# Prompt sparse attention: units of one head against units of four heads

## What was changed

The unit is now four heads of one query block (32 units), and all loops are written out. The scores are plain float32 with a contraction over 64 rows: the keys are held twice, on partitions 0 to 63 and 64 to 127, and the left part of a score row is made from the lower rows of the array, the right part from the upper ones. The masks are added in PSUM by matmuls with the identity in fp32r. Scores, maxima and exponentials go in rounds (one head, selected branch, or window and compressed branch), two rounds in PSUM at a time. POOL scales each row of probabilities by gate over sum before it is transposed. The transposed probabilities of four heads (512 columns) are the moving operand, and the values (64 columns) are stationary; even and odd key blocks collect in the two halves of PSUM's partitions, and a product with two stacked identities adds them. The result stays in SBUF, transposed, in the tile that later holds the residual; `split_mixed` takes the place of the store, the load and the transposes, and the residual is loaded at the start of the projection.

```diff
             @block.scalar
             def _(act):
+                act.dma_start(res, put).then_inc(got, 16)
...
-            def _(act):
-                act.dma_start(res, put).then_inc(got, 16)
             @block.sync
...
-def nsa_prompt(nc, tag, z, qk, cmask, causal, early, KP, VC, gates, ident, out):
+def nsa_prompt(nc, tag, z, qk, cmask, causal, early, KP, VC, gates, ident, oT):
...
+    EH = 4
+    UN = HC // EH
+    UNITS = PT * UN
+    RING, LEAD = 10, 4
+    RM, TM = 8, 4
     SELW, WINW = SEQ, (WT + 1) * P
+    CM = SELW + WINW
+    KTURNS, QTURNS = 2 * KVH * PT // 4, 6
+    ROUNDS = 2 * EH * UNITS
...
+    sel_n = lambda u: u // UN + 1
+    win_0 = lambda u: max(0, u // UN - WT)
+    win_n = lambda u: u // UN + 1 - win_0(u)
+    groups = lambda u: sel_n(u) + win_n(u) + 1
+    pairs = lambda u: (groups(u) + 1) // 2
+    lead = lambda u, g: min(ROUNDS, 2 * EH * (u + 1) + LEAD + (2 * EH * g + groups(u) - 1) // groups(u))
+    rounds = lambda u, g: range(lead(u, g - 1) if g else (lead(u - 1, groups(u - 1) - 1) if u else 0), lead(u, g))
...
+        kT = sb("kT", [P, 2, KVH, SEQ])
+        qrow, qrow2 = sb("qrow", [P, CQ]), sb("qrow2", [P, HC, 2, DC])
+        qT = sb("qT", [P, 2, HC, P])
+        qcT = sb("qcT", [P, 2, HC // 2, P])
+        identR, causalR, earlyR = (sb(n, [P, P], FR) for n in ("identR", "causalR", "earlyR"))
+        cmaskR = sb("cmaskR", [P, PT, DC], FR)
+        mx, nm, l, w = (sb(n, [P, RM, 3]) for n in ("mx", "nm", "l", "w"))
+        pT = sb("pT", [P, TM, EH, P])
+        I2 = sb("I2", [P, DC])
+        ohalf = sb("ohalf", [P, 2, EH, P])
+        psS, psP = pb("psS", [P, 2, 1024]), pb("psP", [P, 2, EH, P])
+        psO, psF = pb("psO", [P, EH, P]), pb("psF", [P, 2, P])
...
+                def score(r):
+                    n, b = r // 2, r % 2
+                    u, e = n // EH, n % EH
+                    i, kv = pos(u)
...
+                    if r >= 2:
+                        pe.wait_ge(exped, r - 1)
...
+                    def mask(x, c, n, m):
+                        M(S[:, c:c + n], identR[:], m, start=fresh[x], stop=False)
+                        fresh[x] = False
+                    mask(diag_bank, c1 - P, P, causalR[:])
+                    if comp and i >= WT:
+                        mask(0, c0, P, earlyR[:])
+                    if comp:
+                        mask(bank, ca, DC, cmaskR[:, i])
+                    ends = {}
+                    def part(x, c, n, q, keys_, shut):
+                        ends[x] = M(S[:, c:c + n], q, keys_, start=fresh[x], stop=shut and not (comp and bank == x))
+                        fresh[x] = False
+                    early_block = comp and i >= WT
+                    if early_block:
+                        part(0, c0, P, q_lo, keys(lo, 0, 1), False)
+                    if nb > na + 1:
+                        part(1, 512, (nb - na - 1) * P, q_up, keys(up, na, nb - 1), False)
+                    x = int(early_block)
+                    part(0, c0 + x * P, 512 - c0 - x * P, q_lo, keys(lo, x, na), True)
+                    if nb > 1:
+                        part(1, c1 - P, P, q_up, keys(up, nb - 1, nb), True)
+                    if comp:
+                        ends[bank] = M(S[:, ca:ca + NCMP_P], qcT[half, j, h // 2], KP[half, kv, 0:NCMP_P], start=False, stop=True)
+                    for x in ends:
+                        ends[x].then_inc(scored, 2 // len(ends))
...
+                def turn(u, g):
+                    t = group_turn(u, g)
+                    free_bank(t)
+                    for e in range(EH):
+                        row = p_[:, (EH * u + e) % RING]
+                        if g < sel_n(u):
+                            last = T(psP[:, t % 2, e], row[:, g * P:(g + 1) * P], ident)
...
+                        if g < sel_n(u):
+                            V, X = vrow[:, 0, g, d], pT[:, f % TM]
+                        elif g < groups(u) - 1:
+                            V, X = vrow[:, 1, win_0(u) + g - sel_n(u), d], pT[:, f % TM]
+                        else:
+                            V, X = VC[0:NCMP_P, DEC_B, d], pT[0:NCMP_P, f % TM]
+                        M(psO[half], V, X, start=g < 2, stop=g >= groups(u) - 2).then_inc(used, 1)
...
+                def finish(u):
+                    pe.wait_ge(o_copied, u + 1)
+                    if u:
+                        pe.wait_ge(f_copied, u)
+                    for e in range(2):
+                        M(psF[e * DC:(e + 1) * DC], I2[:], ohalf[:, u % 2, e::2], start=True, stop=True).then_inc(final, 1)
...
+                for u in range(UNITS):
+                    for g in range(groups(u)):
+                        for r in rounds(u, g):
+                            score(r)
+                        for m in queries(u, g):
+                            turn_queries(u // UN + 1, m, query_turn(u, m))
+                        if g == 0:
+                            pe.wait_ge(scaled, EH * (u + 1))
+                        turn(u, g)
+                        if g % 2 or g == groups(u) - 1:
+                            k = g // 2
                             if k:
+                                product(u, k - 1)
+                            elif u:
+                                product(u - 1, pairs(u - 1) - 1)
+                            if k == 1 and u:
+                                finish(u - 1)
...
+                def exps(r):
+                    n, b = r // 2, r % 2
+                    u, e = n // EH, n % EH
+                    act.wait_ge(max_ready, r + 1)
+                    if n >= RING and b == 0:
+                        v = (n - RING) // EH
+                        act.wait_ge(turned, group_turn(v, groups(v) - 1) + 1)
+                    c0, c1 = score_area(u, b)
+                    row, S, m = p_[:, n % RING], psS[:, r % 2], n % RM
+                    to = SELW if b else 0
+                    a.activation(row[:, to:to + c1 - c0], S[:, c0:c1], ACT.Exp, scale=SC, bias=nm[:, m, 1 + b:2 + b], accum_out=l[:, m, 1 + b:2 + b])
+                    if b:
+                        ca = comp_area(e)
+                        a.activation(row[:, CM:CM + NCMP_P], S[:, ca:ca + NCMP_P], ACT.Exp, scale=SC, bias=nm[:, m, 0:1], accum_out=l[:, m, 0:1])
+                    a.drain().then_inc(exped, 1)
...
+                    copy(oT[:, h2:h2 + 2, i * P:(i + 1) * P], psF[:]).then_inc(f_copied, 1)
...
+                def maxima(r):
+                    n, b = r // 2, r % 2
+                    u, e = n // EH, n % EH
+                    m = n % RM
+                    dve.wait_ge(scored, 2 * r + 2)
+                    c0, c1 = score_area(u, b)
+                    S = psS[:, r % 2]
+                    v.reduce_max(mx[:, m, 1 + b:2 + b], S[:, c0:c1], AX.X)
+                    if b:
+                        ca = comp_area(e)
+                        v.reduce_max(mx[:, m, 0:1], S[:, ca:ca + NCMP_P], AX.X)
...
+                    v.tensor_scalar_max(w[:, m], l[:, m], 1e-30)
+                    v.drain()
+                    v.reciprocal(w[:, m], w[:, m])
+                    v.drain()
+                    v.tensor_tensor(w[:, m], w[:, m], gates[:, i, h:h + 2], ALU.mult).then_inc(w_ready, 1)
...
+                    v.tensor_copy(ohalf[:, u % 2], psO[:]).then_inc(o_copied, 1)
...
+                g = nc.gpsimd
+                for n in range(EH * UNITS):
+                    pool.wait_ge(w_ready, n // 2 + 1)
+                    row, m, u = p_[:, n % RING], n % RM, n // EH
+                    for br, at, c in ((1, 0, sel_n(u) * P), (2, SELW, win_n(u) * P), (0, CM, NCMP_P)):
+                        g.tensor_tensor(row[:, at:at + c], row[:, at:at + c], w[:, m, br:br + 1].to_broadcast([P, c]), ALU.mult)
+                    g.drain().then_inc(scaled, 1)
...
+def split_mixed(nc, tag, oT, rows, ident, hi, lo):
...
+                    last = nc.tensor.transpose(ps[:, k], x[:, 2 * k:2 * k + 2].rearrange("p h d -> p (h d)"), ident[0:NS, 0:NS])
+                last.then_inc(turned, 1)
+            @block.scalar
+            def _(act):
+                for k in range(KD):
+                    nc.scalar.activation(hi[:, k, 0:SEQ], oT[:, k, 0:SEQ], ACT.Copy).then_inc(hi_done, 1)
+                act.wait_ge(filled, 1)
+                nc.scalar.activation(hi[:, :, SEQ:TOK], oT[:, :, SEQ:TOK], ACT.Copy).then_inc(hi_done, 1)
+            def low(eng, e, k):
+                eng.wait_ge(hi_done, k + 1)
+                e.tensor_tensor(lo[:, k, 0:SEQ], oT[:, k, 0:SEQ], hi[:, k, 0:SEQ].bitcast(F32), ALU.subtract)
+            @block.vector
+            def _(dve):
+                for k in range(0, KD, 2):
+                    low(dve, nc.vector, k)
+                dve.wait_ge(turned, 1)
+                nc.vector.tensor_copy(oT[:, :, SEQ:TOK], ps[:])
+                nc.vector.drain().then_inc(filled, 1)
+                dve.wait_ge(hi_done, KD + 1)
```

(120 more changed lines are left out.)

315 lines of the change are left out of this document (126 added, 189 removed).

## The program it belongs to

```python
def masked_softmax(s, mask):
    s = jnp.where(mask, s, -jnp.inf)
    m = jnp.max(s, axis=-1, keepdims=True)
    m = jnp.where(jnp.isfinite(m), m, 0.0)
    p = jnp.exp(s - m)
    return p / jnp.maximum(jnp.sum(p, axis=-1, keepdims=True), 1e-30)
...
def nsa_attend(q, q_rot, gates, t, kc, vc, cmp_end, gather_sel, kw, vw, kw_pos, n_slc):
...
    p_cmp = masked_softmax(ein('bqhgd,bnhd->bqhgn', q, kc) * scale, mc)
    o_cmp = ein('bqhgn,bnhd->bqhgd', p_cmp, vc)
...
    o_sel = ein('bqhgk,bqhkd->bqhgd', masked_softmax(ein('bqhgd,bqhkd->bqhgk', q_rot, ks) * scale, ms), vs)
...
    o_win = ein('bqhgn,bnhd->bqhgd', masked_softmax(ein('bqhgd,bnhd->bqhgn', q_rot, kw) * scale, mw), vw)
    o = gates[..., 0:1] * o_cmp + gates[..., 1:2] * o_sel + gates[..., 2:3] * o_win
    return o.reshape(B, Q, H_C * DH_C)
```

## Baseline

| what | us |
|---|---|
| time, median of 3 runs (lowest to highest) | 5585.62 (5570.57 to 5588.23) |
| profiled execution, its own time | 5565.37 |
| profiled execution, span of the trace | 5563.7 |
| PE busy in the span | 4051.5 (73%) |
| DVE / ACT / POOL busy in the span | 1828.5 / 1019.5 / 1325.7 |
| first transpose of the keys in the prompt attention | starts at 3348.2 |
| first and last transpose of probabilities | start at 3381.5 and 4306.5 |
| rows turned for the output projection, first and last load | start at 4576.4 and 4603.2 |
| first load of output projection weights | starts at 4619.5 |

### Profiler output for the unedited kernel

One profiled execution on the slowest core, in us unless ns is written; L12 is line 12 of the kernel. 1 busy time (PEld: TensorE's weight loads), 2 busy tenths in 40 slices (PEclk: granted clock), 3 DMA queues, 4 the chain that ended last, 5 costly groups with the idle time before them and its releaser, 6 DMA issues. The chain is left out here.

```text
span 5563.7 us, 69532 instructions
## 1 busy us (share of the span) xinstructions
PE 4051.5 (73%) x24188; PEld 3747.8 (67%) x24188; DVE 1828.5 (33%) x4052; ACT 1019.5 (18%) x2308; POOL 1325.7 (24%) x916
## 2 busy tenths in 40 slices
PE   3999054444507999996935666888888458999998
PEld 3998043344407999996825565777777237899998
DVE  3000422234344322322031214665566222423223
ACT  1000033301121100101000112344444110200002
POOL 3332400000004333335230002221111003433333
PEclk7999555555657999997965665689899668999999
DMA  3222511151141111112773211110000322111111
GB/s 120 85 85 74 197 48 52 51 213 43 53 162 53 46 50 42 42 48 75 272 250 73 58 40 41 27 25 21 22 20 16 102 91 64 43 47 42 46 46 55
DMA packets 402964, 408.87 MB, mean 73 GB/s; under 512 B 119937, under 2 KB 367458, under 8 KB 399254
## 3 DMA queue, kind: packets, MB, share of 16 engines
q1 hardware_dynamic: 357834, 272.31, 16.1%
q10 hardware_dynamic: 32396, 82.64, 4.6%
q0 software_dynamic: 12528, 51.14, 2.6%
HBM read 335.78 MB, written 138.47 MB: 85 GB/s over the span
## 5 line engine op out<-in xcount | busy, mean ns | idle before, releaser
L549 PE MATMUL ffn_ps<-ffn_x_hi,ffn_w_hi 128*128 128x384 f32 (+1 forms) x2112 | 687.9, 326 | 17.8 <-DVE ffn_x_lo L223 17.8
L549 PE MATMUL ffn_ps<-ffn_x_lo,ffn_w_hi 128*128 128x384 f32 (+1 forms) x2112 | 684.3, 324 | 0.0
L549 PE MATMUL ffn_ps<-ffn_x_hi,ffn_w_lo 128*128 128x384 f32 (+1 forms) x2112 | 682.9, 323 | 0.0
L395 POOL TENSOR_TENSOR ffn_w_hi<-ffn_w,ffn_zero 128x1024 fp32r<-128x1024 f32 (+2 forms) x152 | 254.0, 1671 | 912.7 <-PE ffn_ps L549 904.8
L549 PEld LDWEIGHTS ffn_ps<-ffn_x_hi,ffn_w_hi 128*128 128x128 f32 x2112 | 398.5, 189 | 20.3 <-issue 19.4
L549 PEld LDWEIGHTS ffn_ps<-ffn_x_hi,ffn_w_lo 128*128 128x128 f32 x2112 | 398.8, 189 | 0.0
L549 PEld LDWEIGHTS ffn_ps<-ffn_x_lo,ffn_w_hi 128*128 128x128 f32 x2112 | 398.7, 189 | 0.0
L2048 PE MATMUL nsa_p_psO<-nsa_p_vrow,nsa_p_pT 128*128 128x64 f32 x2112 | 325.0, 299 | 47.1 <-ACTq L1955 37.4
L2048 PEld LDWEIGHTS nsa_p_psO<-nsa_p_vrow,nsa_p_pT 128*128 128x128 f32 x2112 | 291.3, 211 | 97.5 <-ACTq L1955 75.3
L549 PE MATMUL ffn_ps<-ffn_h_hi,ffn_w_hi 128*128 128x384 f32 (+1 forms) x1056 | 344.7, 326 | 16.8 <-DVEq L617 16.8
L549 PE MATMUL ffn_ps<-ffn_h_lo,ffn_w_hi 128*128 128x384 f32 (+1 forms) x1056 | 343.5, 325 | 0.0
(11 more groups left out here) (512 smaller groups left out, 8055.9 us busy)
## 6 DMA issues: line engine op xcount, KB each, us to landing
out<-in_cache_a_kv ACTq DMA_DIRECT2D x8, 4088.0 KB
ffn_w<-in_w_ffn_gate SPq DMA_DIRECT2D x44, 512.0 KB, 3.8
ffn_w<-in_w_ffn_up SPq DMA_DIRECT2D x44, 512.0 KB, 3.8
z_ab<-ab_in_o SPq DMA_DIRECT2D x90, 218.0 KB, 2.0
ab_in_w<-in_w_in_ab POOLq DMA_DIRECT2D x10, 1744.0 KB, 8.3
dil_s_kv<-in_cache_a_kv SPq DMA_DIRECT2D x16, 1024.0 KB, 32.6
cmp_pg<-in_cache_c_cmp_kv SPq DMA_DIRECT2D x128, 128.0 KB, 2.0
nsa_s_kv<-in_cache_c_sel_kv SPq DMA_DIRECT2D x128, 128.0 KB, 2.1
```

The costliest lines, as they stand in the source:

```text
L395: g.tensor_tensor(hi, raw, zero.to_broadcast([P, kc * P]), ALU.subtract)
L549: last = nc.tensor.matmul(bank(q)[:, 0:n], x[:, slot, k], y[:, k, c:c + n], start=(k == 0 and m == 0), stop=(k == kc - 1 and m == 2))
```

## A guess before measuring

PE, the busiest engine, was taken as the bound in the prompt attention: 32 units near 670 us instead of 925 save 255, the output path 25 more, less 15 for low clock, giving 5320 us, between 5220 and 5440.

## Measured

Faster: a run takes 4.5% less time than it did.

The changed kernel takes 5333.44 us (median of 4 runs, 5327.34 to 5335.47) against 5584.73 us before (5570.57 to 5588.23): a ratio of 0.9553, 95% interval 0.9534 to 0.9571. It is faster by 251 us.

A forecast was written before the change was run, and what follows sets the result against it.

The forecast's parts named there:

- Products: Prompt attention on PE: 0.88 us per 512 float32 columns on half the array; with overlap three quarters of the sum stays.
- The last block: Block 7 of the prompt attention: 27 us per four heads against 31, with products 9, scores with masks 10, rest 1.5.
- The early blocks: Early blocks of the prompt attention: larger gain, about 11 us for four heads in block 0, rising to 29.
- The sum: Attention loop: 32 units near 670 us in place of 925, so 255 go.
- The clock as a source of gain: Prompt attention: the clock counted only as a cost, 15 us subtracted for a longer stretch at low clock.
- Waits: Prompt attention: the old unit waits in its chain in early blocks, so the gain is larger there.
- POOL and DVE: Last block: POOL's scaling, about 14 us per unit, and DVE, about 18, stay below PE.
- Output path: After attention: 43 us of storing, reloading and turning rows become copies of about 17, 25 gained; residual's load hides behind first products.
- The way to a slower end: Last units: halves do not overlap, clock near 0.5, PE needs 61 us, ending near 5750; chance of slower 0.04.

## Review

### Why the prediction was right, and where its reasons were not

The time was forecast as 5320 us and came out at 5333. The forecast gain was 265 us: 255 in the attention loop less 15 for the clock, and 25 in the output path. The traces show 211 and 26; the medians differ by 251, the spans of the two traces by 238.

The main cause of the gain is that PE in the prompt attention waits less and runs at the upper clock for more of the time. By the estimate of PE's work as its busy time times the mean granted clock, 87 of the 211 us that the loop lost are idle time of PE, 98 the clock, and only 26 less work. Two runs show what it hangs on. The same instructions with the score rounds of a unit in one block instead of spread took 5543 us (ratio 0.9917 instead of 0.9553): over the stage equal work (640 and 636 us), idle time 107 instead of 50 us, a clock of 0.75 instead of 0.91. With the old form of the product, values moving in 64 columns, the changed kernel took 5435 us, with a clock of 0.84 instead of 0.92 in the loop and, by the estimate, 58 us more work.

Step by step:

- **Products.** The forecast said that 512 columns in float32 on half the array cost 0.88 us and that of two on different halves three quarters of the sum stays. With all products in one half a pair took 1.86 us, so one costs about 0.9; with both halves in use a pair took 1.01, and a single product 1.00. The overlap is complete for two products of 128 rows, better than forecast; the closing pairs of blocks 5 and 7, 128 rows with 63, do not overlap (two starts 1.00 us apart), and no run shows why. Undoing the overlap cost 86 us of time. The Trainium skill, TensorEngine Tiling (Array Packing), section Theoretical Speedup, gives up to a factor of 2 for a dimension of 64; the traces agree with 1.86 / 1.01 = 1.84. In the Trainium skill the same page's section Key Properties adds that a change of tiling mode drains the engine. Four transposes took 0.59 us ahead of a half-array product, 0.49 ahead of a product on the whole array and 0.41 ahead of a mask on the whole array, so I estimate 0.1 to 0.2 us for the change. The forecast's 13.2 us for the old products of four heads do not follow from its two records of 0.11 us (that gives 12.3); the four stretches of products in the head that it read (from 4271.21) add up to 3.4 us, 13.6 for four.
- **The last block.** 27 us per four heads were forecast, 26.6 measured in the first unit, with 10 for scores and masks (measured 1.29 + 1.28 us per head, 10.3). But the 31.0 it was compared with came from one head at a granted clock of 1.00. Over the first eight heads of the last block the kernel before took 75.5 us (4162.29 to 4237.83, starts of its stores), 37.8 per four: by comparing with 31.0 the forecast left out the clock and the waits of the kernel before, and so most of this block's gain.
- **The early blocks: the step that failed.** About 11 us per unit were forecast for block 0, rising to 29, 670 us in all, with the larger gain in the early blocks. Measured were 19.2 in block 0 and 717.7 for the loop, 48 more, and the gain was smallest at the start: 4.5 us in block 0 (81.2 to 76.7), 25 per block on average in blocks 1 to 6, 57 in block 7, whose last units have no next scores to make. The clock is the reason in the main: it was 0.65 and 0.76 in the first 179 us, with PE busy for 89 and 91% of the time, while the sum used times at full clock. By the estimate, the first 79 us (4.1 units) held 46 us of work, which is the 11 per unit of the forecast; 25 us for the low clock and 9 of idle time came on top.
- **The sum: luck.** Over the whole loop the work is 620 us by the estimate, 50 less than the forecast 670. The low clock cost 54 us and idle time 44, for which 15 were kept. The total came close because these errors cancel in part.
- **The clock as a source of gain.** The forecast had it as a cost only. In the kernel before the low clock cost about 152 us by the estimate. Four unused matmuls of 192 columns per head, put into a wait of the kernel before, raised the clock from 0.81 to 0.87 and made the kernel 0.7% faster, though they are work.
- **Waits.** The forecast had the old unit waiting in its chain, in early blocks. It waited everywhere: 131 us in all. With the old form of the product in the changed kernel 18 us were left, and the loop was 104 us shorter than before on equal busy time. The written-out loops alone gave 0.2%; the masks in PSUM by matmul alone gave about 18 us, at the edge of what was measured. The order removes the larger part: putting the rounds into one block brought back 57 us of waiting, though that block is of four heads and the kernel before has one of a single head. In the changed kernel they are spread between transposes and products, so that scores, maxima, exponentials and POOL's scaling of the next unit run beneath them.
- **POOL and DVE** stayed below PE, as forecast: 295 and 404 us busy in a loop of 718.
- **Output path.** 25 us were forecast, 26 measured, by two errors that cancel. The copies take 15.8 us instead of 49.1 (with the copy of sample rows, which the forecast left out), a gain of 33. But the residual's load was to hide and does not: it starts together with the first weights' load, which then takes 15.4 us instead of 4.8, 10.6 us lost on the path. That the one delays the other is argued from their times; no run moved the residual's load. The remaining 3 us lie in the sample group's attention in between.
- **The way to a slower end**, no overlap and a clock near one half, did not come. (Its 34 us for a last unit without overlap do not follow from the forecast's own terms, which give 30, and its 5750 us are not added up.) Even with all products in one half the kernel stayed at 0.9707.

What stays open: how the 98 and 87 us divide between the single parts of the change. The parts act on one another (the product's form moves the clock, the order moves both), so the amounts that each experiment gives back (203, 96, 86 and 18 us) do not add up to the whole. The row-tiled scores, the units of four heads and POOL's scaling were not undone by themselves.

### What to carry to other kernels

Compare a stage's length with its busy time and its granted clock before counting instructions: a stage that is 86% busy at a clock of 0.81 can lose a fifth of its time or more with almost equal work. When PE's queue holds a chain that other engines must answer (scores, maximum, exponential), spread its rounds between work that is ready, rather than putting them in a block. If the values are 64 wide, make them stationary, stream several heads at once, and let the two halves of the array run in pairs; a single product at the end costs as much as a pair (1.00 and 1.01 us here), and so does each product of a pair with 128 and 63 rows.

### What the hardware showed that was not expected

PE's busy share did not tell its clock. With values moving in 64 columns PE was 97% busy between 3460 and 3560 us and the clock was 0.57, mostly the lower level of 1.2 GHz; with 512-column products it was 91% busy and the clock 0.76. In the kernel before it was 90% busy at 0.50, and with unused matmuls added 86% busy at 0.70. The Trainium skill, TensorE: Matmul & The Clock Gate, section What's actually happening, says that the throttled state is the default and that activity of PE releases it; the added matmuls agree in direction.

Adding work made a kernel faster: 512 unused matmuls more, a ratio of 0.9932.

The clock changes inside a unit. With the rounds in one block it had fallen to the lower level there (six score records in 2.08 us instead of 1.13, with PE waiting 0.59 us ahead of them) and was at the upper one again among the transposes and products that followed (eight transposes in 1.97, then in 1.09 us). PE was 89% busy over that stage, and the mean clock was 0.75.
